# First block taken tile by tile, the second tile's mixing set among the first tile's expert rows, and every eighth of those rows added by VectorE

### Which function is being tuned?

```python
def first_block(...):
    h = h + hybrid_mixer(rmsnorm(h, norm1_g[l]), w_in[l], ..., w_out[l])
    h = h + peer_ffn(rmsnorm(h, norm2_g[l]), w_peer_q[l], sub_keys1[l], sub_keys2[l], expert_u[l], expert_v[l])

def hybrid_mixer(hn, ...):
    sbq, sbk, sbv, gq, gk, gv, gr, glr = jnp.split(hn @ w_in, offsets, axis=-1)
    sb_o = rmsnorm(stick_breaking_attention(sbq, sbk, sbv), sb_norm_g)
    gla_o = rmsnorm(gated_linear_attention(gq, gk, gv, lg), gla_norm_g) * jax.nn.silu(gr)
    return jnp.concatenate([sb_o, gla_o], axis=-1) @ w_out

def sb_query_block(q_blk, q_pos, k, v):
    z = jnp.einsum('bhqd,bhkd->bhqk', q_blk, k) * (SB_HEAD_DIM ** -0.5)
    mask = jnp.arange(L)[None, :] < q_pos[:, None]
    log_1m = jnp.where(mask, jax.nn.log_sigmoid(-z), 0.0)
    between = lax.cumsum(log_1m, axis=3, reverse=True) - log_1m
    a = jnp.where(mask, jnp.exp(jax.nn.log_sigmoid(z) + between), 0.0)
    return jnp.einsum('bhqk,bhkd->bhqd', a, v)

def peer_ffn(hn, w_peer_q, sub_keys1, sub_keys2, expert_u, expert_v):
    q = (t @ w_peer_q).reshape(T, PEER_HEADS, 2, PEER_HALF)
    s1, s2 = q[:, :, 0] @ sub_keys1, q[:, :, 1] @ sub_keys2      # per head, top 16 of each,
    sc, pos = lax.top_k(cand, PEER_TOPK)                         # top 16 of their 256 sums
    act = jax.nn.gelu(jnp.einsum('nkd,nd->nk', expert_u[e], xt), approximate=False)
    return jnp.einsum('nk,nkd->nd', g * act, expert_v[e])
```

### What does the change do?

- Attention, GLA, norms, output product, queries and scores of block 1 are parted by tiles of 128 tokens. Tile 0 alone is done ahead of the expert rows. Tile 1's share is cut into pieces that stand in the programs of TensorE, ScalarE and VectorE among the 128 expert rows of tile 0: one attention head every 5 rows (rows 0 to 44), the norms and the output product at rows 45 to 84, the queries and scores at rows 85 to 111.
- The triangle masks of tile 1's attention are made by VectorE with a product in place of GpSimd's select.
- `w_peer_q` (4 MB) and the keys are loaded a second time for tile 1. These loads and those of `w_in2` (7 MB) now come within the expert stage. Other weights and temporaries change their places.
- In tile 0, V rows 5, 13, 21, ... (16 of 128) are multiplied by their weight and added to the residual `h` by VectorE. They need no diagonal matrix of ScalarE and no product of TensorE.

The core of the diff:

```diff
-GLA_FACTORS = {1: 0, 2: 1, 3: 2, 4: 3}
+GLA_FACTORS = {1: 0, 2: 1}
 GLA_UNITS = 4
+ZW = (2 * P, 3 * P)
+
+
+SECOND_PACE = 5
+OUT_FROM, PQ_FROM, PQ_PACE = 53, 85, 3
+
+
+VECTOR_SLOT = 5
+
+
+def by_vector(r):
+
+    return r % RING == VECTOR_SLOT and r < TILE_ROWS
+
+
+def rows_before(r, vector):
+
+    return sum(by_vector(x) == vector for x in range(r))
...
+            sp_q.wait_ge(S("proj_made"), STEP_END[2])
+            sp_q.dma_start(blk(2, [KD, W_COLS]), block_of(w_out, 0)).then_inc(S("w_out_loaded0"), 16)
             sp_q.wait_ge(S("proj_made"), STEP_END[3])
             sp_q.dma_start(blk(3, [KD, W_COLS]), block_of(w_out, W_COLS)).then_inc(S("w_out_loaded1"), 16)
             sp_q.wait_ge(S("proj_made"), STEP_END[4])
-            sp_q.dma_start(blk(4, [KD, W_COLS]), block_of(w_peer_q, 0)).then_inc(S("w_pq_loaded"), 16)
-            sp_q.dma_start(blk(0, [KD, W_COLS]), block_of(w_in2, 0)).then_inc(S("w_in2_loaded"), 16)
-            sp_q.wait_ge(S("pv_made"), SB_HEADS)
-            sp_q.dma_start(blk(2, [KD, W_COLS]), block_of(w_out, 0)).then_inc(S("w_out_loaded0"), 16)
+            sp_q.dma_start(blk(0, [KD, W_COLS]), block_of(w_peer_q, 0)).then_inc(S("w_pq_loaded"), 16)
+            sp_q.dma_start(blk(4, [KD, W_COLS]), block_of(w_peer_q, W_COLS)).then_inc(S("w_pq_loaded"), 16)
             sp_q.wait_ge(S("proj_made"), len(PJ))
-            sp_q.dma_start(blk(5, [KD, W_COLS]), block_of(w_peer_q, W_COLS)).then_inc(S("w_pq_loaded"), 16)
-            sp_q.dma_start(blk(1, [KD, W_COLS]), block_of(w_in2, W_COLS)).then_inc(S("w_in2_loaded"), 16)
-
-            sp_q.wait_ge(S("mix_turned"), 4)
-            sp_q.dma_start(keyT[:, :, :], keys).then_inc(S("keys_loaded"), 16)
+            sp_q.dma_start(keyT_of[0], keys).then_inc(S("keys_loaded"), 16)
+
+
+            sp_q.wait_ge(S("mix_made"), 2)
+            for i in range(2):
+                sp_q.dma_start(blk(2 + i, [KD, W_COLS]), block_of(w_peer_q, i * W_COLS)).then_inc(S("w_pq_loaded"), 16)
+            sp_q.dma_start(keyT_of[1], keys).then_inc(S("keys_loaded"), 16)
+            sp_q.wait_ge(S("score_ready"), UNITS)
+            sp_q.dma_start(hM2[0:META, :], meta2).then_inc(S("h2_loaded"), 16)
+            for i in range(2):
+                sp_q.dma_start(blk(2 + i, [KD, W_COLS]), block_of(w_in2, i * W_COLS)).then_inc(S("w_in2_loaded"), 16)
+            sp_q.wait_ge(S("dot_ready"), TILE_ROWS)
             sp_q.dma_start(wtail[:, :, :], w_in2.rearrange("(k p) n -> p k n", p=P)[:, :, 1024:1792])\
                 .then_inc(S("w_in2_loaded"), 16)
...
-                    pool.wait_ge(S("row_used"), r + 1 - RING)
+                    if by_vector(r - RING):
+                        pool.wait_ge(S("row_added"), rows_before(r - RING + 1, True))
+                    else:
+                        pool.wait_ge(S("row_used"), rows_before(r - RING + 1, False))
                 nc.gpsimd.indirect_dma_start(
...
-                nc.scalar.activation(diag[:, r % DIAGS, :], ident[:, :], ACT.Copy, scale=gw[:, p, k:k + 1])\
+                weight = nc.scalar.activation(gw[:, p, k:k + 1], ggel[:, p, k:k + 1], ACT.Copy, scale=gate[:, u % 3, k:k + 1])
+                if by_vector(r):
+                    weight.then_inc(S("weight_ready"), 1)
+                    return
+                link(weight)
+                n = rows_before(r, False)
+                if n >= DIAGS:
+
+                    act.wait_ge(S("row_used"), n + 1 - DIAGS)
+                nc.scalar.activation(diag_of[u // HEADS][:, n % DIAGS, :], ident[:, :], ACT.Copy, scale=gw[:, p, k:k + 1])\
                     .then_inc(S("diag_ready"), 1)
...
+            def second_mixing(r):
+
+                i, at_ = divmod(r, SECOND_PACE)
+                if at_ == 1:
+                    if i < SB_HEADS:
+                        sb_soft(1, i)
+                    if 1 <= i <= SB_HEADS:
+                        sb_weights(1, i - 1)
+                    if i in (2, 3):
+                        factors(2, i - 2)
+                    if i in (5, 6):
+                        factors(3, i - 5)
+                if r == OUT_FROM - 6:
+                    head_roots(1)
+                if r == OUT_FROM - 1:
+                    mix_turned_out(1)
+                if r == OUT_FROM + 26:
+                    second_root(1)
+                c, at_ = divmod(r - PQ_FROM, PQ_PACE)
+                if 1 <= c <= HEADS and at_ == 0:
+                    queries_out(1, c - 1)
+                if 1 <= c <= HEADS and at_ == 2:
...
+            def add_row(r):
+
+                u, k = divmod(r, TOPK)
+                n = rows_before(r, True)
+                dve.wait_ge(S(f"v_row{r % RING}"), (r // RING + 1) * 16)
+                dve.wait_ge(S("weight_ready"), n + 1)
+                if n:
+                    dve.wait_ge(S("row_added"), n)
+                nc.vector.scalar_tensor_tensor(
+                    out=h[:, 0, :], in0=vring[r % RING], scalar=gw[:, u % 2, k:k + 1], in1=h[:, 0, :],
+                    op0=ALU.mult, op1=ALU.add).then_inc(S("row_added"), 1)
+
             def add_experts(t):
...
+            def second_mixing(r):
+
+                i, at_ = divmod(r, SECOND_PACE)
+                if at_ == 2 and i < SB_HEADS:
+                    sb_softplus(1, i)
+                    m = SB_HEADS + i
+                    keep_past(sp_of[1][:, m % 2, P:2 * P], "sp_made", m + 1, "sp_masked")
+                if at_ == 2 and 1 <= i <= SB_HEADS:
+                    m = SB_HEADS + i - 1
+                    keep_past(aT_of[1][:, m % 2, P:2 * P], "aT_made", m + 1, "aT_masked")
+                if at_ == 4 and 1 <= i <= SB_HEADS:
+                    sb_out(1, i - 1)
+                if i in (4, 7):
+                    u = 2 if i == 4 else 3
+                    if at_ in (0, 1):
+                        gla_products(u, (at_,))
+                    if at_ == 3:
+                        gla_mask(u)
+                if i in (5, 8) and at_ == 1:
+                    gla_out(2 if i == 5 else 3)
+                if r in (OUT_FROM - 8, OUT_FROM - 7):
+                    squares(1, r - OUT_FROM + 8)
+                if r in (OUT_FROM - 5, OUT_FROM - 4):
+                    head_norm(1, r - OUT_FROM + 5)
+                if r == OUT_FROM - 1:
+                    mix_turned_out(1)
+                if r == OUT_FROM + 25:
+                    add_mixed(1)
+                if r == OUT_FROM + 27:
+                    second_norm(1)
+                if r in (OUT_FROM + 30, OUT_FROM + 31):
+                    second_turned_out(1, r - OUT_FROM - 30)
...
                     dot(u, k)
+                    if u * TOPK + k >= 1 and by_vector(u * TOPK + k - 1):
+                        add_row(u * TOPK + k - 1)
+                    second_mixing(u * TOPK + k)
...
-            def sb_scores(i):
+            def sb_scores(t, i):
                 c, r = i // 2, slice(64 * (i % 2), 64 * (i % 2) + 64)
-                z = pairs[i % 2]
-                if i >= 2:
-                    pe.wait_ge(S("aT_made"), i - 1)
-                mm(z[:, 0:256], sbkT[r, c, META:META + P], sbqT[r, c, :], True, False)
-                mm(z[:, 256:512], sbkT[r, c, 0:P], sbqT[r, c, :], False, False)
-                mm(z[:, 512:640], sbkT[r, c, META + P:TOK], sbqT[r, c, P:SEQ], True, False).then_inc(S("z_made"), 1)
-
-            def sb_sums(i):
-
-                z = pairs[i % 2]
-                s = sp[:, i % 2, :]
-                pe.wait_ge(S("sp_masked"), i + 1)
-                mm(z[:, 0:256], ntri[:, :], s[:, 0:256], False, False)
-                mm(z[:, 128:256], neg1[:, :], s[:, 512:640], False, True)
-                mm(z[0:META, 256:512], ntri[0:META, 0:META], s[0:META, 256:512], False, False)
-                mm(z[0:META, 256:512], neg1[:, 0:META], s[:, 0:256], False, False)
-                mm(z[0:META, 384:512], neg1[:, 0:META], s[:, 512:640], False, True)
-                mm(z[:, 512:640], ntri[:, :], s[:, 512:640], False, True).then_inc(S("s_made"), 1)
-
-            def sb_values(i):
-                a = aT[:, i % 2, :]
+                z, q = ps(z_bank(t, i)), sbqT[r, t, c, :]
+                m = t * SB_HEADS + i
+                if m >= 2:
+                    pe.wait_ge(S("aT_made"), m - 1)
+                mm(z[:, 0:P], sbkT[r, c, META:META + P], q, True, False)
+                if t == 1:
+                    mm(z[:, P:2 * P], sbkT[r, c, META + P:TOK], q, False, False)
+                mm(z[:, ZW[t] - P:ZW[t]], sbkT[r, c, 0:P], q, False, False).then_inc(S("z_made"), 1)
+
+            def sb_sums(t, i):
+
+                z, m = ps(z_bank(t, i)), t * SB_HEADS + i
+                x, w = sp_of[t][:, m % 2, :], ZW[t]
+                pe.wait_ge(S("sp_masked"), m + 1)
+                mm(z[:, 0:P], ntri[:, :], x[:, 0:P], False, t == 0)
+                if t == 1:
+                    mm(z[:, 0:P], neg1[:, :], x[:, P:2 * P], False, True)
+                    mm(z[:, P:2 * P], ntri[:, :], x[:, P:2 * P], False, True)
```

(166 more changed lines are left out.)

411 lines of the change are left out of this document (223 added, 188 removed).

### What does the profiler show before the change?

One profiled execution on the slowest core, in us unless ns is written; L12 is line 12 of the kernel. 1 busy time (PEld: TensorE's weight loads), 2 busy tenths in 40 slices (PEclk: granted clock), 3 DMA queues, 4 the chain that ended last, 5 costly groups with the idle time before them and its releaser, 6 DMA issues.

```text
span 1285.1 us, 12299 instructions
## 1 busy us (share of the span) xinstructions
PE 1062.3 (83%) x3960; PEld 626.1 (49%) x3960; DVE 707.1 (55%) x1545; ACT 524.7 (41%) x1271; POOL 528.7 (41%) x569
## 2 busy tenths in 40 slices
PE   5989997896787877777777777777876987999996
PEld 5767774482232222222222222222336954998995
DVE  5332214226766666666677566665557473645743
ACT  5244222024444344443446344435535532534632
POOL 0000000007777777777777777777770000000000
PEclk8987767998999999999999999998997979999998
DMA  9400506109999999999999999999980171345430
GB/s 360 152 1 1 196 1 235 76 1 345 410 407 409 408 408 406 408 406 409 405 409 384 380 409 409 410 405 404 409 336 1 66 262 66 114 182 180 182 130 33
DMA packets 104203, 341.01 MB, mean 265 GB/s; under 512 B 10080, under 2 KB 10096, under 8 KB 104016
## 3 DMA queue, kind: packets, MB, share of 16 engines
q0 software_dynamic: 73856, 268.73, 52.8%
q1 hardware_dynamic: 30288, 71.55, 15.2%
HBM read 339.20 MB, written 1.05 MB: 265 GB/s over the span
## 4 chain that ended last, share of the span: by engine, by line
PE 46%; POOL 26%; issue 9%; DMA 7%; ACT 6%; DVE 6%; SPq 0%; DVEq 0%; POOLq 0%; ACTq 0%
PE banks L1519 13%; POOL wblk L481 13%; POOL wblk L475 13%; PE banks L1504 8%; PE banks L1834 7%; DMA wblk<-in_expert_u,small 6%; PE banks L1694 6%; PE banks L1720 3%; PE banks L1671 2%; PE banks L1791 2%; PE banks L1647 2%; ACT L705 1%; ACT L691 1%; DVE wblk L1191 1%; ACT area L710 1%
## 5 line engine op out<-in xcount | busy, mean ns | idle before, releaser
L1694 PE MATMUL banks<-wblk,area 128*128 128x512 f32 x1024 | 517.8, 638 | 153.4 <-ACT area L710 151.4
L1191 DVE SCALAR_TENSOR_TENSOR wblk<-wblk,area 128x1024 f32<-128x1024 f32 x256 | 313.8, 1226 | 247.4 <-DMA wblk<-in_expert_u,small 247.4
L1694 PEld LDWEIGHTS banks<-wblk,area 128*128 128x128 f32 x1024 | 185.0, 197 | 482.8 <-ACT area L710 319.9
L475 POOL DMA_INDIRECT wblk<-in_expert_u,small x256 | 262.9, 1027 | 161.9 <-PE banks L1671 84.1
L481 POOL DMA_INDIRECT wblk<-in_expert_v,small x256 | 246.1, 961 | 78.0 <-issue 74.1
L705 ACT ACTIVATE small<-small 128x1 f32<-128x1 f32 x256 | 51.8, 202 | 354.3 <-DVE wblk L1191 353.7
L710 ACT ACTIVATE area<-ident,small 128x128 f32<-128x128 f32 x256 | 102.8, 401 | 8.4
L1834 PE MATMUL banks<-area_r 128*128 128x256 f32 x512 | 93.8, 286 | 2.2 <-DVE area_r L1409 2.2
L1519 PE MATMUL banks<-wblk_r,area_r 128*128 128x512 f32 x384 | 87.8, 389 | 0.0
L1834 PEld LDWEIGHTS banks<-area_r 128*128 128x128 f32 x512 | 81.3, 195 | 2.8 <-DVE area_r L1409 2.6
L449 POOL TENSOR_SCALAR_AFFINE_SELECT wblk<-wblk 128x128 f32<-128x128 f32 x32 | 8.6, 294 | 171.7 <-DVE wblk L974 135.0
(11 more groups left out here) (281 smaller groups left out, 1249.0 us busy)
## 6 DMA issues: line engine op xcount, KB each, us to landing
wblk<-in_w_ff SPq DMA_DIRECT2D x16, 2048.0 KB, 8.8
wblk<-in_w_in SPq DMA_DIRECT2D x8, 2048.0 KB, 11.2
wblk<-in_w_out SPq DMA_DIRECT2D x4, 2048.0 KB, 7.8
wblk<-in_w_peer_q SPq DMA_DIRECT2D x2, 2048.0 KB, 10.3
wblk<-in_expert_u,small POOLq DMA_INDIRECT x256, 6.6
wblk<-in_expert_v,small POOLq DMA_INDIRECT x256, 6.6
area<-in_w_in SPq DMA_DIRECT2D x1, 3072.0 KB, 15.2
row<-in_rows SPq DMA_DIRECT2D x1, 2564.0 KB, 21.5
```

The lines of the kernel that those rows point to most:

```text
L475: nc.gpsimd.indirect_dma_start(out=uring[r % RING], out_offset=None, in_=expert_u, in_offset=bass.IndirectOffsetOnAxis(ap=uidx[:, u % 3, k ...
L1191: nc.vector.scalar_tensor_tensor(out=uring[r % RING], in0=uring[r % RING], scalar=1.0, in1=hn2[:, u // HEADS, :], op0=ALU.mult, op1=ALU.mu ...
L1694: ins = nc.tensor.matmul(pairs[t][:, 512 * half:512 * half + 512], diag[:, r % DIAGS, :], vring[r % RING][:, 512 * half:512 * half + 512], ...
```

### How fast was the old version?

| | |
|---|---|
| median of 3 runs | 1292.35 us (1283.99 to 1304.9) |
| profiled execution | 1286.88 us, span in the trace 1285.1 us |
| busy: TensorE matmul / VectorE / ScalarE / GpSimd | 83% / 55% / 41% / 41% of the span |
| mean granted TensorE clock | 0.924 of full |
| DMA moved | 341.01 MB, 265 GB/s over the span |
| expert rows (gathers) | from about 289 us to about 958 us of the span |

### Faster or slower?

The kernel now needs 2.4% more time.

The changed kernel takes 1318.74 us (median of 4, 1318.44 to 1319.4) against 1290.36 us for the kernel before in the same comparison: ratio 1.0237, 95% interval 1.0196 to 1.0279, so it is slower by 2.0 to 2.8%. The profiled execution has a span of 1317.1 us, 32.0 us more than before.

The account below looks back on a forecast made before the run. TensorE was taken to bound the kernel up to 289 us, then the DMA engines to about 958 us. From 1292 us, 75 less for the earlier start, plus 29 for loads and 10 for late rows: 1256 us, range 1228 to 1290.

Parts of the forecast that it names:

- to begin about 75 us earlier: Ahead of the first gather: with tile 1's share gone, the first gather starts about 75 us earlier than 289 us.
- forecast 15: Output product ahead of the first gather: half of its 29.28 us goes, 15 us.
- forecast 12: Query phase ahead of the first gather: eight steps of 3.65 us with half the columns give an estimated 12 us.
- attention and GLA were put at 40 us: Products of 88 to 213 us: fall by about half, as tile 1 had the larger key range, about 40 us.
- were put at 29 us: DMA-full stage: second query weights and keys plus 7 MB of block 2's weights, about 12 MB at 409 GB/s, cost 29 us.
- 10 us were allowed for attention rows that fall behind: Attention phase among the rows: engines wait for one another in each head, every five rows; 10 us lost.
- The reverse case that the prediction named: Tile 1's in-order waits stop dot products 8 us in nine head periods, also queries: 100 us lost, about 1325; slower 0.09.
- TensorE's 306 us fit into 328 us of DMA time: Tile 0's 128 rows: TensorE's 226 us plus about 80 us of tile 1's mixing fit DMA's 328 us, little slack.
- Two table changes a head were counted: Attention phase among the rows: ScalarE changes tables twice in each head, within the 10 us allowed.
- the VectorE rows only ease TensorE: Tile 0's rows: VectorE rows only keep TensorE under the DMA time and remove nothing from the path.

### Why was the prediction wrong?

Forecast were 1256 us and a gain of about 36 us; measured were 1318.74 us and a loss of about 28. The main cause: in the first 45 expert rows, where tile 1's attention now stands, each head makes the engines wait for one another in a ring, and ScalarE's table loads are the largest part of it that a run removed. These rows took 200.1 us in place of 118.7, 81.4 us more, and ate up the whole 78.9 us by which the rows began earlier. The ring is this: TensorE makes a head's scores, ScalarE takes its functions of them and then makes the weights of the next expert rows, TensorE multiplies the V rows that waited for those weights and then the head's sums and values, VectorE copies the values and only then takes the next dot product, on which ScalarE's next weight waits. For one head of five rows it took 24.8 us: 12.3 us of TensorE's products, 5.1 us of four table loads, 5.2 us of ScalarE's functions and 1.8 us of VectorE. Five rows took 12.8 us before.

Point by point:

- The expert rows were to begin about 75 us earlier, as tile 1's share leaves the front. This held: the first dot product came at 215.2 us in place of 294.1, 78.9 us earlier. The output product fell by 12.5 us (forecast 15) and the eight query steps by 13.1 us (forecast 12). The output product began 52.4 us earlier, where attention and GLA were put at 40 us.
- The second load of the query weights and the loads of block 2's weights, now in a stage full of DMA, were put at 29 us. Rows 45 to 255 took 30.6 us more than before (24.5 and 6.1). The page shows 4.72 MB more on the weights' queue, and 7.34 MB of it moved into the stage: at 409 GB/s 29.5 us. The two sizes agree in part by luck. From row 45 at 415 us to the first of these loads at 497.8 us DMA moved only 345 GB/s, an estimated 13 us of its time at 409 GB/s; against that, 52 rows' gathers had been issued at row 45 in place of 48. No run took the loads away, so what they cost is not shown.
- 10 us were allowed for attention rows that fall behind. This is the step that failed: rows 0 to 45 took 81.4 us more. None of the added loads stands in these rows, and DMA's share there was 0.75 in place of 1.02. The reverse case that the prediction named, 8 us lost in each of nine head periods, is near what happened: 81.0 us in the eight periods in which a head starts, 10.1 us each, and 0.5 us in the ninth. But it was held unlikely (a chance of 0.09 for slower). Its time was also added up wrongly: with 100 us in place of 10 the sum is 1346 us and not about 1325, so that 1325 lies near the measured 1318.74 is luck. The loss that it saw in the query phase too was not seen beyond the 24.5 us of rows 45 to 128.
- The reason given for the 10 us was that TensorE's 306 us fit into 328 us of DMA time over the 128 rows of tile 0. TensorE's busy time there was 313.6 us, near the forecast, yet the rows took 439.2 us. A sum of busy times says nothing of a ring of waits. In rows 0 to 45 TensorE was busy 132.6 of 199 us and yet waited 71.9 us for the diagonal matrices of ScalarE, while ScalarE waited 70.5 us for VectorE's dot products and VectorE 43.3 us for TensorE's values and 34.1 us for ScalarE's Ln. Each engine takes its work in program order, so a piece of attention that waits holds back the row behind it.
- Two table changes a head were counted; the trace shows four loads of 1.28 us, before Exp, Ln, Exp and Gelu, and 40 loads in rows 0 to 45 in place of 9. In the attention ahead of the rows none was paid, since a table with both Exp and Ln is loaded by name once and stays. Gelu, needed for every row, drives it out. With that table loaded by name again in each head, 24 loads fell away and 9 came in. The kernel took 1287.84 us, 30.9 us less than the changed kernel, and rows 0 to 45 took 166.2 us: 33.9 of the 81.4 us went with these loads. The Trainium skill's "ScalarE: Activation LUTs", section "Table sets: the hidden batching unit", says that Ln and then Exp need one load, as one set holds both. With the set loaded by name the trace agrees, with no load between Exp, Ln and Exp. Where it was not named the trace differs: a tiny Ln put first in each head brought a load of its own and removed none (1328.47 us), so here the measurement decides. The rule of the Trainium skill in the same section, to batch by set and not by function, agrees with this case.
- VectorE's waits are a second, smaller part. With its share of the attention moved one to three rows back the kernel took 1306.60 us, 12 us less than the changed kernel, and ScalarE's wait for the scores grew from 12.6 to 44.8 us in their place. The table loaded by name and the later waits together came to 1278.86 us, with rows 0 to 45 at 159.2 us, still 40.5 us above the kernel before. So about half of the 81.4 us stays open between TensorE's products in the ring, 15 table loads more than before (19.2 us, some of them hidden), waits that moved, and the granted clock, 0.80 in rows 0 to 45 of the changed kernel in place of 0.94. Leaving out half of the V products of these rows gave only 6.1 us, while the granted clock fell from 0.80 to 0.61.
- The prediction held that the VectorE rows only ease TensorE and take nothing off the path. That was too low: with all V rows by TensorE the kernel took 1326.35 us, 7.6 us more, and rows 0 to 45 took 207.3 us in place of 200.1. In these rows TensorE's products are links of the ring.

### What carries over to other kernels?

Before work is laid among the steps of a pipeline, follow one step around all in-order engines and add up the ring: scores, activation with its table loads, product, copy, next step. Where the ring (24.8 us here) is longer than the steps' own pace (12.8 us), each period loses the difference, however much idle time the busy shares promise, and the shares have to be taken over the rows that hold the work, not over the whole tile. On ScalarE count the functions in the order in which they will stand after the change, as interleaving brings back table loads that a grouped stage paid once.

### What did the runs show of the hardware that was not expected?

- A table load took 1.283 us each time, and the next activation could begin right behind it: in one head of the changed kernel the load began at 287.54 us and the activation at 288.84 us, and the function before it had ended at 287.52 us. The Trainium skill's "ScalarE: Activation LUTs", section "What ACT_TABLE_LOAD costs", adds about 1.38 us of drain to each switch; no such gap stands between the functions of a head in these traces.
- Less work for TensorE lowered its clock. With half of the V products in rows 1 to 44 left out, its mean granted clock in rows 0 to 45 was 0.61 in place of 0.80, and the mean of a 64x128 product rose from 315 to 417 ns. 76 matmul records fewer would have saved an estimated 47 us, at the 98.0 us that 158 of them kept it busy; its busy time fell by 12.3 us.
